# Attention: the product of queries with the keys' low parts as two products of 64 rows on the two halves of the array's rows

### What is the reference?

```python
def blocked_gqa_attention(q, k, v):
    b, s, _, d = q.shape
    nb = s // Q_BLOCK
    qb = q.reshape(b, nb, Q_BLOCK, N_KV_HEADS, Q_PER_KV, d).transpose(1, 0, 2, 3, 4, 5)
    scale = HEAD_DIM ** -0.5

    def one_block(qblk):
        sc = jnp.einsum('bqkgd,bskd->bkgqs', qblk, k).astype(jnp.float32) * scale
        p = jax.nn.softmax(sc, axis=-1)
        return jnp.einsum('bkgqs,bskd->bqkgd', p.astype(v.dtype), v)
...
def encoder_layer(...):
    ...
    attn_out = blocked_gqa_attention(q, k, v)
    conv_out = conformer_conv(u, conv_w, conv_b, conv_ln_g, conv_ln_b)
    mix = jnp.concatenate([attn_out, conv_out], axis=-1) @ w_out
    x = x + gate1 * mix
    ...
    x = x + gate2 * expert_choice_ffn(h2, w_router, w_gate, w_up, w_down)
```

### What was edited?

For prompt slots, the product with the keys' low parts is replaced. Before, for each 512 keys, there was one product of 128 rows with the low parts. Now there are two products of 64 rows: the query's high part on rows 0 to 63 with the low parts of keys 0 to 511, and the query's high part on rows 64 to 127 with the low parts of keys 512 to 1023, each into a PSUM bank of its own. The term of low query times low key is no longer computed for the prompt. As the high part of a head stands in one half of the partitions only, ScalarE copies it into the other half (`twins`, two copies per prompt step, one step ahead), into the place of the low keys that are now unused. VectorE writes the low part of a prompt tile's keys into one half only. The sample slots keep their products. One semaphore of the router is replaced by counts on another, since a new one is needed.

```diff
--- before.py
+++ after.py
@@ -166,6 +166,9 @@
     q_st = put("q_st", [P, NT, NH, P], F32R, Z2)
     k_hi = put("k_hi", [P, NKV, TOK], F32R, Z2 + 40960)
     k_lo = put("k_lo", [P, NKV, TOK], F32R, Z2 + 51200)
+    twin_low = put("twin_low", [P, 2, QPK // 2, P], F32R, Z2 + 51200 + 2048)
+    twin_high = put("twin_high", [P, 2, QPK // 2, P], F32R, Z2 + 51200)
+    HALF_TILES = PROMPT_TILES // 2
     v_rows = put("v_rows", [P, NT, NKV, HD], F32, Z2 + 61440)
     a_t = put("a_t", [P, CC, A_ROW], F32, Z2 + 71680)
     qk = [put(f"qk{i}", [P, 10, HD], F32, Z3 + 10240 + 2560 * i) for i in range(2)]
@@ -372,7 +375,7 @@
         router_shifted = sem("router_shifted")
         router_exp = sem("router_exp")
         router_sum = sem("router_sum")
-        router_inv = sem("router_inv")
+        twin_ready = sem("twin_ready")
         aff_ready = sem("aff_ready")
         aff_turned = sem("aff_turned")
         aff_copied = sem("aff_copied")
@@ -488,6 +491,7 @@
         SLOTS = len(slots)
         first_slot = [slots.index((s, 0)) for s in range(STEPS)]
         last_slot = [n - 1 for n in first_slot[1:]] + [SLOTS - 1]
+        prompt_steps = [s for s in range(STEPS) if not is_sample(s)]
         sample_steps = [s for s in range(STEPS) if is_sample(s)]
 
         def mixed_by(q):
@@ -1003,6 +1007,12 @@
                 act.activation(c_t[s][:, c, :], c_t[s][:, c, :], ACT.Identity, scale=half_ln[:, c:c + 1],
                                bias=half_ln[:, CC + c:CC + c + 1]).then_inc(silu_parts, 1)
 
+            def twins(i):
+                j, t = steps[prompt_steps[i]][0:2]
+                own = q_st[:, place[t], QPK * j:QPK * (j + 1), :].bitcast(F32)
+                act.activation(twin_high[HD:P, i % 2, :, :], own[0:HD, 0:QPK:2, :], ACT.Copy)
+                act.activation(twin_low[0:HD, i % 2, :, :], own[HD:P, 1:QPK:2, :], ACT.Copy).then_inc(twin_ready, 1)
+
             def gate_row_out(n):
 
                 act.wait_ge(gate_rows_ready, n + 1)
@@ -1031,6 +1041,8 @@
                 if q == NT - 1:
                     high_out(NT - 2, 1)
                 scaled_q(q)
+                if q == place[steps[0][1]] + 2:
+                    twins(0)
 
             def move_rows():
                 act.wait_ge(rows_copied, 3)
@@ -1098,6 +1110,8 @@
             for n, (s, h) in enumerate(slots):
                 if n + 1 < SLOTS:
                     exponent(n + 1)
+                if h == 0 and s in prompt_steps[:-1]:
+                    twins(prompt_steps.index(s) + 1)
                 if s and h == 1:
                     inv_rows_out(s - 1)
                 if s == 0 and h == 1:
@@ -1488,13 +1502,21 @@
                 if n >= 2:
                     pe.wait_ge(probs_ready, n - 1)
                 if is_sample(s):
-                    parts = [(g, SS_TOK * g, P * t0, SS_TOK) for g in range(QPK)]
+                    for g in range(QPK):
+                        c = SS_TOK * g
+                        for part, ks in enumerate((k_hi, k_lo)):
+                            last = pe.matmul(two[n % 2][:, c // 512, c % 512:c % 512 + SS_TOK], q_st[:, place[t], j * QPK + g, :],
+                                             ks[:, j, P * t0:P * t0 + SS_TOK], start=(part == 0), stop=(part == 1))
                 else:
-                    parts = [(h, c, c, 512) for c in range(0, SP_TOK, 512)]
-                for g, c, k0, w in parts:
-                    for part, ks in enumerate((k_hi, k_lo)):
-                        last = pe.matmul(two[n % 2][:, c // 512, c % 512:c % 512 + w], q_st[:, place[t], j * QPK + g, :], ks[:, j, k0:k0 + w],
-                                         start=(part == 0), stop=(part == 1))
+                    own, i = q_st[:, place[t], j * QPK + h, :], prompt_steps.index(s)
+                    for c in range(2):
+                        pe.matmul(two[n % 2][:, c, :], own, k_hi[:, j, 512 * c:512 * c + 512], start=True, stop=False)
+                    if h == 0:
+                        pe.wait_ge(twin_ready, i + 1)
+                    below = twin_low[0:HD, i % 2, h // 2, :] if h % 2 else own[0:HD, :]
+                    above = own[HD:P, :] if h % 2 else twin_high[HD:P, i % 2, h // 2, :]
+                    pe.matmul(two[n % 2][:, 0, :], below, k_lo[0:HD, j, 0:512], start=False, stop=True)
+                    last = pe.matmul(two[n % 2][:, 1, :], above, k_lo[HD:P, j, 512:1024], start=False, stop=True)
                 last.then_inc(scores_ready, 1)
 
             def turn_probs(n):
@@ -1913,7 +1935,7 @@
                                                  q_st[rows, q, b:NH:2, :].bitcast(F32), ALU.subtract)
                 else:
                     src = bank(q_bank(q, 1))[0:HD, 0:NKV * P].rearrange("d (j q) -> d j q", j=NKV)
-                    for lo in (0, HD):
+                    for lo in (0, HD) if t >= PROMPT_TILES else (HD * (t // HALF_TILES),):
                         last = dve.tensor_tensor(k_lo[lo:lo + HD, :, P * t:P * (t + 1)], src,
                                                  k_hi[0:HD, :, P * t:P * (t + 1)].bitcast(F32), ALU.subtract)
                 last.then_inc(t_free[n % 2], 1)
@@ -2267,9 +2289,9 @@
             def affinities(g, v, m, inv):
                 dve.wait_ge(router_exp, g + 1)
                 dve.tensor_reduce(m, v, AX.X, ALU.add).then_inc(router_sum, 1)
-                dve.wait_ge(router_sum, g + 1)
-                dve.reciprocal(inv, m).then_inc(router_inv, 1)
-                dve.wait_ge(router_inv, g + 1)
+                dve.wait_ge(router_sum, 2 * g + 1)
+                dve.reciprocal(inv, m).then_inc(router_sum, 1)
+                dve.wait_ge(router_sum, 2 * g + 2)
                 dve.tensor_tensor(v, v, inv.unsqueeze(len(inv.shape)).to_broadcast(list(v.shape)), ALU.mult).then_inc(aff_ready, 1)
```

### What did one profiled run look like?

How to read it: one execution, slowest core, us unless ns; L and a number is a source line. 1 busy time by engine, 2 the same in 40 slices (tenths; PEclk the granted TensorE clock), 3 DMA queues, 4 the chain that set the end, 5 groups by cost and what they waited for, 6 DMA issues and landing times.

```text
span 1446.9 us, 28144 instructions
## 1 busy us (share of the span) xinstructions
PE 1373.0 (95%) x10481; PEld 1084.7 (75%) x10481; DVE 1106.8 (76%) x1540; ACT 874.2 (60%) x1435; POOL 299.4 (21%) x263
## 2 busy tenths in 40 slices
PE   4999999899999899993999999999999999999997
PEld 1988988678888777772777777777777777777775
DVE  1898989679899974367877788777977788777875
ACT  2756345577778862234666676667666676667662
POOL 0000023245555602211111111111111111111100
PEclk9999999999999999995999999999999999999999
DMA  9722213300002013327888988889888988798861
GB/s 361 262 88 88 89 56 124 115 2 1 1 2 118 2 44 117 143 99 286 310 296 287 324 280 299 283 291 326 302 271 285 336 272 302 284 310 296 304 222 19
DMA packets 114314, 285.59 MB, mean 197 GB/s; under 512 B 10694, under 2 KB 16938, under 8 KB 110665
## 3 DMA queue, kind: packets, MB, share of 16 engines
q1 hardware_dynamic: 106568, 263.73, 49.6%
q0 software_dynamic: 7680, 20.98, 6.6%
HBM read 261.61 MB, written 23.07 MB: 197 GB/s over the span
## 4 chain that ended last, share of the span: by engine, by line
PE 90%; DVE 4%; ACT 2%; DMA 2%; issue 1%; POOL 1%; SPq 0%; POOLq 0%; ACTq 0%; DVEq 0%
PE banks L1705 13%; PE banks L1706 12%; PE banks L1710 12%; PE banks L1730 12%; PE banks L1377 6%; PE banks L1389 6%; PE banks L1585 5%; PE banks L1496 4%; PE banks L1532 4%; PE banks L1509 4%; PE banks L1290 1%; PE banks L1357 1%; DMA ada<-in_ada_w 1%; PE banks L1737 1%; PE banks L1763 1%
## 5 line engine op out<-in xcount | busy, mean ns | idle before, releaser
L1193 ACT ACTIVATE high<-raw 128x1024 fp32r<-128x1024 f32 x384 | 398.6, 1061 | 110.4 <-PE banks L1710 101.9
L2356 DVE TENSOR_TENSOR low<-raw,high 128x1024 fp32r<-128x1024 f32 x384 | 447.9, 1219 | 10.6 <-PE banks L1730 10.1
L1966 DVE SCALAR_TENSOR_TENSOR c_t<-a_t,taps,c_t 128x256 f32<-128x256 f32 (+2 forms) x330 | 211.5, 696 | 1.0 <-ACT c_t L871 1.0
L1705 PE MATMUL banks<-high,x_hi 128*128 128x512 f32 x512 | 202.9, 396 | 0.0
L1706 PE MATMUL banks<-high,x_lo 128*128 128x512 f32 x512 | 199.9, 390 | 0.0
L1710 PE MATMUL banks<-low,x_hi 128*128 128x512 f32 x512 | 157.8, 389 | 0.0
L1705 PEld LDWEIGHTS banks<-high,x_hi 128*128 128x128 f32 x512 | 96.0, 188 | 26.3 <-issue 6.6
L1730 PE MATMUL banks<-raw,xs_t 128*32 128x256 f32 x2048 | 115.4, 384 | 0.0
L1710 PEld LDWEIGHTS banks<-low,x_hi 128*128 128x128 f32 x512 | 96.1, 188 | 20.4
L1706 PEld LDWEIGHTS banks<-high,x_lo 128*128 128x128 f32 x512 | 96.2, 188 | 19.2
L1705 PE MATMUL banks<-high,hid_hi 128*128 128x512 f32 x256 | 101.3, 396 | 0.0
(11 more groups left out here) (278 smaller groups left out, 2841.4 us busy)
## 6 DMA issues: line engine op xcount, KB each, us to landing
raw<-in_w_gate SPq DMA_DIRECT2D x128, 512.0 KB, 6.0
raw<-in_w_up SPq DMA_DIRECT2D x128, 512.0 KB, 6.8
raw<-in_w_down SPq DMA_DIRECT2D x64, 1024.0 KB, 4.9
ada<-in_ada_w SPq DMA_DIRECT2D x24, 1024.0 KB, 7.2
x_in<-in_x_prompt SPq DMA_DIRECT2D x4, 1024.0 KB, 7.4
w_out_sb<-in_w_out SPq DMA_DIRECT2D x1, 4096.0 KB, 14.1
x_again<-in_x_prompt SPq DMA_DIRECT2D x4, 1024.0 KB, 5.6
out_prompt<-x SPq DMA_DIRECT2D x8, 512.0 KB, 2.7
```

Of the source, the lines that this page charges most:

```text
L1193: act.activation(high[c % RING][:, :], raw[ph][:, k, :], ACT.Copy).then_inc(hi_ready, 1)
L1705: pe.matmul(bank(b + h), s_hi_k, w_high[:, half], start=(k == 0), stop=False)
L1966: dve.scalar_tensor_tensor(out=c_t[s][:, c, :], in0=a_t[:, c, bass.ds(k + o, n)], scalar=taps[:, c, bass.ds(k, 1)], in1=c_t[s][:, c, :], o ...
L2356: dve.tensor_tensor(low[ph if home is None else home][:, k, :], raw[ph][:, k, :], high[c % RING][:, :].bitcast(F32), ALU.subtract).then_in ...
```

### How long did it take before?

| | before |
|---|---|
| median of three runs | 1447.94 us |
| the profiled execution | 1448.66 us, span 1446.9 us |
| TensorE (PE) products busy | 1373.0 us (95%) |
| VectorE (DVE) busy | 1106.8 us (76%) |
| ScalarE (ACT) busy | 874.2 us (60%) |
| GpSimd (POOL) busy | 299.4 us (21%) |
| chain that ended last, TensorE's share | 90%; scores (L1496) 4%, transposes of probabilities (L1509) 4%, weighing (L1532) 4% |

### What happened to the run time?

The kernel needs nearly the same time, 0.17% more.

The changed kernel takes 1450.07 us (median of 19 runs, 1449.43 to 1451.5), the kernel before 1447.94 us (19 runs, 1446.24 to 1448.97): ratio 1.0017, 95% interval 1.001 to 1.0024, so 1.4 to 3.5 us slower.

What follows compares the result with a forecast made beforehand. TensorE was taken to bound the attention, VectorE its last 50 us. Slots costing 0.17 to 0.28 us more, times 64, gave 11 to 18 us; 3 to 7 absorbed left about +8: 1456 us, 1444 to 1466 in 8 of 10 cases.

Steps and rivals of the forecast that it cites:

- TensorE sets the pace: Attention stage, 283 to 500 us: TensorE busy 206.5 of 217 us bounds it; VectorE takes over in the last 50 us.
- The pair runs side by side: Score products of each slot: two 64-row products likely overlap, so four products take 0.70 us instead of 0.93.
- A change of shape costs 0.20 us, 0.40 per slot, so that a slot costs at least 0.17 us more: In each of 64 attention slots: switching to 64 rows and back adds 0.40 us, against 0.23 saved.
- The second product of the pair can start 0.11 us late, by a weight load: In each slot's 64-row pair: a weight load of about 0.11 us may delay the second product; slot cost up to 0.28.
- Idle time and VectorE's full last stretch absorb 3 to 7 us: Attention stage: TensorE's 10.5 idle us and VectorE's full last 50 us hide 3 to 7 of 11 to 18 us added.
- ScalarE's copies, 13 us, are mostly hidden: Attention stage: 32 copies of 256 columns, 0.40 us each, run beside ScalarE's 170 of 217 us, sometimes delaying an awaited copy.
- VectorE's smaller work ahead of the attention brings under 1 us: Before the attention, where TensorE leads: VectorE loses one small subtraction per prompt tile, worth under 1 us.

### Why the prediction had the direction right and the size wrong

The main cause: each prompt slot changes the array from 128 rows to 64 and back, and the two changes take 0.35 us, more than the 0.23 us of the product that runs beside the other. Four full products, the kernel before, take 1447.9 us; three full ones without a change of shape took 1439.0; four with the two changes and nothing side by side took 1461.7; the pair side by side, which has both, takes 1450.1. By slot, for one whose scores follow a product of 64 columns, that is 1.82, 1.59, 2.17 and 1.95 us. Over all kinds of prompt slots the net loss is 0.10 to 0.13 us, so 64 slots lose about 7 us. Only 2.1 us appear at the end. VectorE's load had made TensorE wait, and at the end run at a lower clock, in the kernel before, and the longer slots mostly took the place of that time: with VectorE's work made light in both kernels they are 7.55 us apart.

The time came out slower, as forecast, but by less than 0.2% (ratio 1.0017). That lies in the band "within 0.2%", to which the prediction gave a chance of 0.09, and not in "slower", to which it gave 0.70.

Point by point:

- "TensorE sets the pace": right. Three products in place of four gained 8.9 us, a pair on one half lost 13.8.
- "The pair runs side by side": right. Both products start at 392.33 us, 3 or 4 ns apart, and with the pair a slot is 0.22 us shorter than with the same two products one after the other (1.95 against 2.17). The rows it was read from did not show it, though. The 59 ns for a 64-column product are also what a full product takes for 128 of its 512 columns (0.23/4 = 57 ns), so products one after the other would give the same average. That column halves overlap too is seen from their starts, which come in pairs about 7 ns apart, one pair every 0.11 us.
- "A change of shape costs 0.20 us, 0.40 per slot, so that a slot costs at least 0.17 us more": near, but too dear. With the low products of 64 rows one after the other on one half, two changes cost 0.35 us (2.17 less 1.82), and the pair against three full products 0.36 (1.95 less 1.59). The 0.20 came from a change between 64 and 128 columns. As the saved product is taken off it, the small error weighs: 0.17 net was forecast at the least, and 0.10 to 0.13 measured.
- "The second product of the pair can start 0.11 us late, by a weight load": this step failed. It starts 3 or 4 ns after the first, and the two weight loads, 0.18 us each, start together as well. With the change's price this term made the slot 0.17 to 0.28 us longer where 0.10 to 0.13 was measured, and the sum 11 to 18 us where about 7 was right. With no late start the sum would have been 11 us, and with 0.35 in place of 0.40 for the two changes 7.7.
- "Idle time and VectorE's full last stretch absorb 3 to 7 us": right in size, and only in part by the mechanism named. With VectorE's work on the convolution's taps cut from 640 columns to 64 in both kernels they are 7.55 us apart, with all of it 2.1, so 5.4 us were absorbed. In the profiled executions some 2.4 us of this are spread over the slots, and 3.1 us fall in the last two slots: the kernel before waits there 2.43 us for a copy of ScalarE, the changed kernel 0.97, and after the longer wait the granted clock falls (0.66 against 1.00 in 500 to 505 us), which costs the kernel before 1.6 us. The prediction had no term for the clock, so that part is luck. In the changed kernel's last 50 us of the attention the chain that ended last lies mostly on VectorE:

```profile
by line: DVE c_t L1988 30.4%; DVE negmax L2127 26.7%; DVE c_t L2089 11.0%; PE banks L1531 8.2%; PE banks L1554 7.6%; PE banks L1513 5.5%; PE banks L1518 4.3%; issue 3.8%; DVE mix_t L2153 2.0%; PE banks L1562 0.9%; DVE inv L2146 0.5%; ACT pr
```

  In the kernel before, the same stretch of the chain lies on TensorE for 93%, though VectorE was never idle in it. Both engines were near their limit there. That 3.1 us are absorbed at the end is read from one execution of each kernel; the amount of 5.4 us is shown by the medians.
- "ScalarE's copies, 13 us, are mostly hidden": right. Without them the kernel took 1451.35 us, no less than with them (1450.07).
- "VectorE's smaller work ahead of the attention brings under 1 us": consistent. The three kernels that have it start the transposes of the first slot at 289.34 to 289.96 us, the four that have not at 290.24 to 290.96; nothing isolates it. The 1.0 us that the changed kernel is ahead there is lost in the next slot, where its granted clock stays at the lower level longer (0.50 against 0.90 in 292 to 294 us). That loss, 1.5 us, had no term in the prediction either.

The total, +2.1 us where +8 was forecast, is the gross price of the slots, forecast at twice its size, less an absorption of the size forecast. The sum itself was loose: the middle of 11 to 18, some 14.5, less the middle of 3 to 7 leaves 9.5 and not 8. Measured with VectorE's work light, the slots' 6.6 us and the clock's 1.5 at the start, less a start that is 0.5 us earlier, come to some 7.6, of which 5.4 are absorbed with VectorE's full work, so the error of the gross price went almost whole into the net. Of the 22 us that two changes with nothing side by side cost, 8.6 were absorbed, near the 7.9 us that the kernel before gained by the lighter work of VectorE alone. That suggests a ceiling; no run was made to test it.

### What carries over to other kernels?

Two products of 64 rows side by side save one product's streaming, here 0.23 us for 512 columns, but on this kernel a round trip to 64 rows and back cost 0.35 us: a single pair per round trip loses, and at these prices two pairs in one (0.46 against 0.35) would be needed to gain; that was not tried. Price a change of array shape from the starts of the same kind of slot, not from the share of busy time or from one product's duration. And where a second engine is close to its limit, most of a small loss can vanish (5.4 of 7.6 us) while more of a larger one shows (13.8 of 22), and a gain reaches the end only in part (8.9 of 15). Look at the granted clock as well before a difference is put down to one engine: here a wait that was 1.5 us longer brought 1.6 us of lower clock with it.

### What did the runs show of the hardware that was not expected?

The weight loads of the two row halves are not staggered: both loads of a pair, and both products, start 3 or 4 ns apart, where products in the whole array start 0.23 us apart. The Trainium skill, "TensorE: Matmul & The Clock Gate", The mechanism, states this overlap for different row groups, with starts about 4 ns apart; the trace agrees. And the change of shape costs the same whether the 64-row products then overlap (0.36 us for two changes, 1.95 less 1.59) or run on one half one after the other (0.35 us, 2.17 less 1.82).

TensorE's granted clock fell after some short waits inside a busy stretch. In the kernel before it was full until TensorE had waited 2.43 us, and then averaged 0.66 over 5 us. With three full products and no change of shape it fell as well, in and after a wait of 2.94 us (0.64 in 490 to 495 us). After waits of 0.97 us (the changed kernel) and 1.94 us (the changed kernel without the copies) it stayed full. Eight transposes and 32 products of 128 columns took 4.51 us after the fall and 2.89 us without it.
